# Three 128-row expert lists and four 64-row lists in one static sequence, the last list in a loop, rows picked by matmul

### What is the reference?

```python
def swiglu(x, w1, w3, w2):
    return (jax.nn.silu(x @ w1) * (x @ w3)) @ w2
...
def moe_swiglu(x, w_router, w1, w3, w2):
    ...
    logits = (xf @ w_router).astype(jnp.float32)
    top_vals, top_idx = lax.top_k(logits, TOP_K)
    gates = jax.nn.softmax(top_vals, axis=-1)
...
    def block_fn(args):
        tok, e = args
        xb = xf[tok]
        return (jax.nn.silu(xb @ w1[e]) * (xb @ w3[e])) @ w2[e]
...
    y = y * gate_buf[:, None].astype(y.dtype)
    out = jax.ops.segment_sum(y, tok_buf, num_segments=n)
...
    for i in range(DEPTH_2):
        ...
        h = layer_norm(DEEPNORM_ALPHA * h + mix, ln1_g[i], ln1_b[i])
        j = i // 2
        if i % 2 == 0:
            f = swiglu(h, ffn_w1[j], ffn_w3[j], ffn_w2[j])
        else:
            f = moe_swiglu(h, w_router[j], moe_w1[j], moe_w3[j], moe_w2[j])
        e = jax.nn.sigmoid(h @ ple_gate_w[i] + ple_gate_b[i]) * (p[i] @ ple_w[i])
        h = layer_norm(DEEPNORM_ALPHA * h + f + e, ln2_g[i], ln2_b[i])
```

### Which lines change?

- The experts of ranks 1 and 2 leave the loop and join the static sequence. Its heavy part is now three experts one after the other (ranks 1, 2, then 0), 126 chunks; the 168 chunks of four 64-row lists (ranks 3 to 6) are laid between them: 3 after each 6 heavy chunks at first, 17 after each 6 of the fullest expert. 294 chunks are static.
- The emptiest expert and whatever overflows, in lists of 64 rows, run in a closing loop of at least one trip, with a ring of 7 slots.
- The static ring has 9 slots; a chunk is split 3 places ahead instead of 2.
- Rows are no longer scattered to DRAM and read back: a selection matrix (VectorE compares the row numbers) is multiplied with the tokens on TensorE, so that each list arrives already turned. Four such gathers lie in the static sequence and one in each trip of the loop.
- The outputs' indirect gather moves into the loop.

```diff
-N_SMALL, HALF = 5, P // 2
-LATE_RING, LATE_HI = 8, 4
-MIDS, EXTRAS = 2, 4
...
+HALF = P // 2
+HEAVY_RANKS, N_SMALL, MAX_TRIPS = (1, 2, 0), 4, 5
+MID_STEPS, HEAVY_STEPS, SMALL_STEPS = 2 * E_STEPS, 3 * E_STEPS, N_SMALL * E_STEPS
+LATE_RING, LATE_HI, LOOP_RING, LOOK = 9, 4, 7, 3
+ROW_64, ROW_SMALL, EXTRA_ROW = 3 * P, 3 * P + HALF, 3 * P + HALF * (1 + N_SMALL)
+ID_LOOP, ID_RANK, ID_TRIPS = 0, MAX_TRIPS, MAX_TRIPS + N_EXP - 1
...
+    heavy = []
+    for u in range(HEAVY_STEPS):
+        heavy += [(u, 0), (u, 1)]
+        if 0 < u <= MID_STEPS:
+            heavy += [(u - 1, 4), (u - 1, 5)]
+        heavy += [(u, 2), (u, 3)]
+        if u >= MID_STEPS:
+            heavy += [(u, 4), (u, 5)]
+    after_mid, after_big = (1, 0, 1, 0, 1, 0), (3, 2, 3, 4, 2, 3)
+    order, small, wanted = [], iter(small), 0
+    for u, c in heavy:
+        order.append(("heavy", u, c))
+        if u == 0 and c < 4:
+            continue
+        some = after_mid[c] if u < MID_STEPS else after_big[c]
+        if u < MID_STEPS and u % E_STEPS == E_STEPS - 1 and c == 3:
+            some = 2
+        if u < MID_STEPS and u % E_STEPS == 2 and c == 5:
+            some = 1
+        for _ in range(some):
+            order.extend([s] if (s := next(small, None)) else [])
+    return order + list(small)
...
+HEAVY_TURN_AT = [AT["heavy", u + 1, 0] if u < MID_STEPS else AT["heavy", u, 3] + 2 for u in range(HEAVY_STEPS)]
+GATHERS = ((ROW_64, P), (ROW_SMALL + HALF, P), (ROW_SMALL + 3 * HALF, HALF), (2 * P, P))
+GATHER_AT = (AHEAD - 1, 20, 30, AT["heavy", E_STEPS - 1, 1])
+EVICTED = (2, 4, 5)
...
+            wait(sp, "router_done", 2)
+            trips = sp.value_load(plan_i[0:1, ID_TRIPS:ID_TRIPS + 1], min_val=1, max_val=MAX_TRIPS)
+            with sp.Fori(0, trips) as t:
+                e = sp.value_load(plan_i[0:1, bass.ds(t, 1)], min_val=0, max_val=N_EXP - 1)
+                with sp.Fori(0, E_CHUNKS // LOOP_RING) as r:
+                    for k in range(LOOP_RING):
+                        sp.wait_ge(chunks_used.sem, t * E_CHUNKS + r * LOOP_RING + (N_DENSE + STATIC - LOOP_RING + k + 1))
+                        sp.dma_start(late_raw(loop_place(k)), w_moe[bass.ds(e * E_CHUNKS + r * LOOP_RING + k, 1)]
+                                     .rearrange("a p n -> p (a n)")).then_inc(late_ready(loop_place(k)), 16)
...
-            for dst, blocks in ((xg_rows, range(BLOCKS)), (y_rows, range(Y_ALWAYS, BLOCKS))):
-                for n in blocks:
-                    pool.dma_start(dst[n * P:(n + 1) * P, :].rearrange("(p a) (c n) -> p (a c) n", p=64, n=SEQ),
-                                   many(ncT[64:128, 0:SEQ], 8, 1)).then_inc(moe_dma, 16)
+            for n in range(EXTRA_ROW, Y_ROWS, P):
+                pool.dma_start(y_rows[n:n + P, :].rearrange("(p a) (c n) -> p (a c) n", p=64, n=SEQ),
...
             wait(pool, "places", 3)
-            wait(pool, "ple_done", 20)
-            pool.wait_ge(moe_dma, ZEROED)
-            for n in range(4):
-                pool.indirect_dma_start(xg_rows, bass.IndirectOffsetOnAxis(dest_i[:, n:n + 1], 0), h[:, n % 2, :], None) \
-                    .then_inc(moe_dma, 16)
-            pool.wait_ge(moe_dma, SCATTERED)
             wait(pool, "router_done", 2)
...
+            with pool.Fori(0, trips) as t:
+                wait(pool, "s_y", t + N_SMALL)
+                keep_halves(bass.ds(t * HALF + (EXTRA_ROW - HALF), HALF), y_small)
+                pool.wait_ge(moe_dma, t * 32 + (ZEROED + 16 * (Y_STORES + 2)))
                 S["y_kept"].on(pool.nop())
-
-            with pool.Fori(0, mids) as i:
-                keep_mid(i)
-            keep_mid(mids)
-            for l in range(N_SMALL - 1):
-                wait(pool, "s_y", l + 1)
-                for c in range(2):
-                    pool.dma_start(y_rows[bass.ds(mids * P + (P + HALF + HALF * l), HALF), 512 * c:512 * c + 512],
-                                   ysb[HALF * c:HALF * c + HALF, 0:512]).then_inc(moe_dma, 16)
-                pool.wait_ge(moe_dma, mids * 16 + (SCATTERED + 16 * (2 * l + 3)))
-                S["y_kept"].on(pool.nop())
-            wait(pool, "places", 4)
-            wait(pool, "b_y", 2)
-            pool.dma_start(y_rows[0:P, :], y_big).then_inc(moe_dma, 16)
-            wait(pool, "b_whole", 1)
-            for c in range(2):
-                pool.dma_start(y_rows[bass.ds(mids * P + P, HALF), 512 * c:512 * c + 512],
-                               y_64[HALF * c:HALF * c + HALF, :]).then_inc(moe_dma, 16)
-            pool.wait_ge(moe_dma, mids * 16 + (SCATTERED + 16 * Y_STORES))
-            S["y_kept"].on(pool.nop())
-            for n in range(4):
-                pool.indirect_dma_start(yg[n], None, y_rows, bass.IndirectOffsetOnAxis(from_i[:, n:n + 1], 0)) \
-                    .then_inc(moe_dma, 16)
+                for n in range(4):
+                    pool.indirect_dma_start(yg[n], None, y_rows, bass.IndirectOffsetOnAxis(from_i[:, n:n + 1], 0)) \
+                        .then_inc(tb_in, 16)
+                pool.wait_ge(tb_in, t * 64 + (32 + 64))
...
+            def gather_list(width):
+
+                for k in range(KT):
+                    bank, at_ = (6 + k // 4, k % 4 * P) if width == P else (6, k * HALF)
+                    for j in range(2):
+                        ins = pe.matmul(ps[bank][:, at_:at_ + width], h[:, j, k * P:(k + 1) * P], sel[:, j, 0:width],
+                                        start=j == 0, stop=j == 1, skip_group_check=True)
+                S["p_g"].on(ins)
+
...
-            with pe.Fori(0, mids) as i:
-                mid_list(i)
...
+                x = (xgT, xgR) if d < 0 else big_x
                 wh, wr = late_split(m, 4)
                 for k in range(4):
                     kk = 4 * (c % 2) + k
-                    split_product(ps[4 + c // 2][:, :], (big_x[0][:, kk, :], big_x[1][:, kk, :]),
-                                  (wh[:, k, :], wr[:, k, :]), kk == 0, kk == KT - 1)
-                held = [(c, (wh, wr) if m < AHEAD else in_fours(late_raw(m)))]
-                if d == 0 and c == 0:
-                    first_held.append(held.pop())
-                elif d == 0 and c == 1:
-                    wait(pe, "p_xv", 1)
-                    held.insert(0, first_held.pop())
-                for n, w in held:
+                    ins = split_product(ps[c // 2][:, :], (x[0][:, kk, :], x[1][:, kk, :]), (wh[:, k, :], wr[:, k, :]),
+                                        kk == 0, kk == KT - 1)
+                if d >= 0:
+                    w = late_raw(m).rearrange("p (k n) -> p k n", k=4)
...
+            trips = pe.value_load(plan_i[0:1, ID_TRIPS:ID_TRIPS + 1], min_val=1, max_val=MAX_TRIPS)
+            wait(pe, "b_hT64", E_STEPS)
+            with pe.Fori(0, trips) as t:
+                wait(pe, "x_sel", t + (len(GATHERS) + 1))
+                gather_list(HALF)
+                for n, (j, c) in enumerate(LOOP_ORDER):
+                    step = t * E_STEPS + (SMALL_STEPS + j)
+                    if c == 0:
+                        wait(pe, "s_hT", step)
+                        if j == 0:
+                            wait(pe, "p_xa", t + (EVICTED[2] + 1))
+                    elif c == 4:
+                        wait(pe, "s_hT", step + 1)
+                        if j == 0:
+                            wait(pe, "s_y", t + N_SMALL)
+                    wait_loop(pe, t, n)
+                    if c < 4:
+                        small_first(lambda kk: loop_x[:, kk, :], late_whole(loop_place(n), 4), c)
+                    else:
+                        small_second(hT_small[j % 2], late_whole(loop_place(n), 2), j, c - 4)
+                    if (j, c) == (0, 3):
+                        turn_small(step)
+                    elif c == 4 and j + 1 < E_STEPS:
+                        turn_small(step + 1)
...
+                b = m + LOOK
+                if b in HEAVY_NO and b >= AHEAD:
+                    wait_late(a, b)
+                    a.wait_ge(chunks_used.sem, N_DENSE + HI_SLOT[b][1])
                     S["w_hi"].on(a.activation(late_hi(b), late_raw(b), ACT.Copy))
...
+            def choose(g):
+
+                first, width = GATHERS[g]
+                fin(v.tensor_scalar(in_list[:, :], dest[:, :], -float(first), None, ALU.add))
+                if g:
+                    wait(v, "p_g", g)
+                else:
+                    wait(v, "m_g", 1)
+                for j in range(2):
+                    ins = v.tensor_scalar(sel[:, j, 0:width], iota[:, 0:width], in_list[:, j:j + 1], None, ALU.is_equal)
+                fin(ins)
+                for j in range(2):
+                    ins = v.scalar_tensor_tensor(sel[:, j, 0:width], iota[:, 0:width], in_list[:, 2 + j:3 + j],
+                                                 sel[:, j, 0:width], ALU.is_equal, ALU.add)
+                S["x_sel"].on(ins)
```

More of the change, by code:

```diff
@@ L137 @@
+    return order + list(small)
 ORDER = _merged_order()
 AT = {part: m for m, part in enumerate(ORDER)}
-LAST = len(ORDER) - 1
+STATIC = len(ORDER)
```

(228 more changed lines are left out.)

570 lines of the change are left out of this document (186 added, 384 removed).

### What does the profiler show before the change?

One profiled execution on the slowest core, in us unless ns is written; L12 is line 12 of the kernel. 1 busy time (PEld: TensorE's weight loads), 2 busy tenths in 40 slices (PEclk: granted clock), 3 DMA queues, 4 the chain that ended last, 5 costly groups with the idle time before them and its releaser, 6 DMA issues.

```text
span 1871.8 us, 28142 instructions
## 1 busy us (share of the span) xinstructions
PE 1800.9 (96%) x11305; PEld 1359.7 (73%) x11305; DVE 989.1 (53%) x1143; ACT 778.4 (42%) x997; POOL 161.4 (9%) x139
## 2 busy tenths in 40 slices
PE   9999999999999999999999999999999999999976
PEld 8977898777988999988877788755555555555532
DVE  6877643467766655577779898821212222221102
ACT  7766533445354543435557677611211222121100
POOL 0032020000011400010203100000000000000000
PEclk9999999999999999999999999999999999999999
DMA  6533477514753655566169999999999999999996
GB/s 249 192 113 105 169 281 268 180 48 161 265 178 126 241 182 193 188 223 208 46 239 350 408 388 365 370 364 393 423 424 423 424 423 416 415 423 423 424 424 258
DMA packets 81096, 532.99 MB, mean 285 GB/s; under 512 B 9472, under 2 KB 12800, under 8 KB 20432
## 3 DMA queue, kind: packets, MB, share of 16 engines
q1 hardware_dynamic: 72704, 501.60, 68.7%
q0 software_dynamic: 7664, 28.64, 4.4%
q10 hardware_dynamic: 608, 1.07, 0.2%
HBM read 513.30 MB, written 14.42 MB: 282 GB/s over the span
## 4 chain that ended last, share of the span: by engine, by line
PE 80%; DVE 7%; DMA 7%; ACT 3%; issue 2%; POOL 0%; DVEq 0%; SPq 0%; ACTq 0%
PE bank L800 72%; DMA ring<-in_w_moe 6%; DVE whi L3272 2%; ACT whi L2387 2%; DVE wrest L3024 1%; PE bank L1015 1%; PE bank L1382 1%; DVE wrest L2430 0%; DMA cst<-in_consts 0%; PE bank L1681 0%; PE bank L1018 0%; PE bank L1189 0%; PE bank L1103 0%; PE bank L1133 0%; PE bank L1389 0%
## 5 line engine op out<-in xcount | busy, mean ns | idle before, releaser
L800 PE MATMUL bank<-ring,arena 128*64 128x256 f32 (+1 forms) x2032 | 243.7, 390 | 9.9 <-DMA ring<-in_w_moe 9.9
L800 PEld LDWEIGHTS bank<-ring,arena 128*64 128x64 f32 x2032 | 142.2, 137 | 107.6 <-issue 34.9
L3024 DVE TENSOR_TENSOR wrest<-ring,whi 128x2048 fp32r<-128x2048 f32 x88 | 203.8, 2357 | 20.7 <-ACT whi L2261 18.9
L800 PE MATMUL bank<-hTh,wrest 128*128 128x256 f32 x608 | 171.3, 282 | 0.0
L2261 ACT ACTIVATE whi<-ring 128x2048 fp32r<-128x2048 f32 x84 | 157.1, 1917 | 22.1 <-DMA ring<-in_w_moe 21.0
L3272 DVE TENSOR_TENSOR whi<-ring,whi 128x2048 fp32r<-128x2048 f32 x31 | 71.1, 2292 | 178.2 <-ACT whi L2387 178.2
L3221 DVE TENSOR_TENSOR arena<-arena,bank 128x256 f32<-128x256 f32 x35 | 14.7, 420 | 211.0 <-ACT arena L2333 211.0
L2430 DVE TENSOR_TENSOR wrest<-ring,fhi 128x2048 fp32r<-128x2048 f32 x33 | 76.5, 2317 | 81.9 <-ACT fhi L1838 81.8
L800 PEld LDWEIGHTS bank<-hTh,wrest 128*128 128x128 f32 x608 | 114.9, 189 | 0.0
L800 PE MATMUL bank<-arena 128*64 128x256 f32 (+2 forms) x832 | 104.8, 372 | 3.7 <-DMA arena<-in_w_moe 3.0
L800 PE MATMUL bank<-ring,bvr 128*64 128x512 f32 x432 | 102.6, 598 | 4.6 <-DMA ring<-in_w_moe 4.4
(11 more groups left out here) (550 smaller groups left out, 4125.6 us busy)
## 6 DMA issues: line engine op xcount, KB each, us to landing
ring<-in_w_moe SPq DMA_DIRECT2D x274, 1024.0 KB, 9.5
ring<-in_w_dense SPq DMA_DIRECT2D x135, 1024.0 KB, 5.0
arena<-in_w_moe SPq DMA_DIRECT2D x62, 1024.0 KB, 10.4
row<-in_rows POOLq DMA_DIRECT2D x17, 512.0 KB, 5.5
xg_rows<-ncR POOLq DMA_DIRECT2D x10, 512.0 KB, 22.4
arena<-arena SPq DMA_DIRECT2D x32, 106.5 KB, 4.2
arena<-in_tbias POOLq DMA_DIRECT2D x2, 1536.0 KB, 8.9
y_rows<-ncR POOLq DMA_DIRECT2D x5, 512.0 KB, 40.2
```

What stands on the lines that cost most here:

```text
L800: ins = pe.matmul(out_, lhsT, rhs, start=start, stop=stop, **more)
L3024: S["w_lo"].on(v.tensor_tensor(wrest[:, s, :], ring[:, s, :], whi[:, n % HI_SLOTS, :].bitcast(F32), ALU.subtract))
```

### How fast was the old version?

| what | value |
|---|---|
| time, median of 3 runs | 1874.23 us (1873.33 to 1876.57) |
| the profiled execution | 1873.73 us, span 1871.8 us |
| TensorE busy | 1800.9 us, 96% |
| TensorE weight loads | 1359.7 us, 73% |
| VectorE busy | 989.1 us, 53% |
| ScalarE busy | 778.4 us, 42% |
| GpSimd busy | 161.4 us, 9% |
| weight and row transfers (hardware queue 1) | 501.60 MB, 68.7% of the engines' span |
| rate in the last third | up to 424 GB/s |

### What was predicted before the run?

TensorE was taken to pace the static part: 722 + 12 + 14 + 17 = 765 us, ending at 1727; the loop's transfers end at 1821; tail 16.6 and 2.4 give about 1840, stated as 1836 us, range 1818 to 1860.

### Faster or slower?

| | before | changed |
|---|---|---|
| time, median of 15 runs each | 1875.49 us | 1870.33 us |
| range | 1873.33 to 1877.22 | 1868.08 to 1875.62 |
| profiled execution, span | 1873.73, 1871.8 us | 1875.62, 1873.9 us |
| TensorE busy, 960 to 1853 us | 847.4 us | 865.4 us |

What follows compares the result with a forecast made beforehand.

Steps and rivals of the forecast that it cites:

- Expert weights set the end: Expert weight transfers: 336 chunks took 902 us, where 831 us is enough at 424 GB/s.
- TensorE, not the queue, paces the static part: Static part of the changed kernel: TensorE's work sets its length, 765 us, ending at 1727.
- The price of a heavy chunk: Static heavy chunks on TensorE: 84 at 2.70 us and 42 at 2.8 us.
- upper bound: Light chunks' 1.8 us was called an upper bound, so about 1840 us was lowered to 1836.
- 210 light parts: Light chunks' work on TensorE in the static part: 210 at 1.8 us each.
- Turns and picking: TensorE's turns of the fullest expert 12 us; picking rows 14 us, for four gathers and the loop's.
- Stalls of 17 us in the static part: Static part: TensorE waits 17 us on splits and at the start.
- The rival: Static part: light and heavy chunks wait for each other, 3 us in each of 21 heavy steps; 1899 us; slower 0.06.
- The loop: 94 us forecast: Closing loop: 7 chunks already in the ring, 35 more at 2.47 us, bubble 4, last chunk 4; ends at 1821.
- The end: After the last chunk: a tail of 16.6 us to the span's end; timed runs 2.4 us over the span.

### Why was the prediction wrong?

The forecast was 1836 us, 39 us faster; it is 5 us faster. The main cause: TensorE had almost no time to spare. In the kernel before it was at work for 847 of the 893 us of the experts' part and waited 45; the change removes 17 us of these waits and adds 18 us of work, 16 of them matmuls that pick rows (20.3 us) in place of cheap transposes (4.3 us). The forecast saw that TensorE would set the pace, but priced its work too low: 21 us too little in the static part, and 14 in the loop behind it. Of the median's 5 us gain the profile can't say each part, since its execution of the changed kernel lost up to 5 us to dips of the granted clock (0.79 in three windows of 8 us).

Point by point:

- **"Expert weights set the end", 902 us of transfers where 831 would do: half right, and misleading.** The queue was short of its rate only in the loop of 128-row lists (375 GB/s), and there because TensorE, busy for 249 of 255 us, used the chunks no faster. Mixing light chunks in did relieve the queue: with half of the light products left out the changed kernel took 1833.9 us at 421 GB/s, the kernel before 1867.3. With all products the late part, 419 GB/s before, fell to 399, because TensorE needs 2.67 us per chunk (786 us for 294), more than the 2.47 us in which one arrives at 424 GB/s. With TensorE's work as it is, the 71 us of slack in the queue were not to be had; the bound was TensorE's 45 us of waits.
- **TensorE, not the queue, paces the static part: right.** From 1100 to 1750 us it is busy without a gap, and taking work from it gives time back: 36.5 us for half of the light products, 5.1 and 9.0 us for half and three quarters of the row picking. That the transfers themselves are slower there is refuted: with half of the light products left out the same transfers move 421 GB/s instead of 399.
- **The price of a heavy chunk: the step that failed first.** The forecast took 2.70 us for the chunks of the 128-row lists, from 222 matmul records in 50 us at 12 a chunk. But in each step of six chunks 4 of the 76 records are transposes of the hidden rows; 222 records are 17.5 chunks, 2.85 us each with their transposes. For the heavy chunks of the fullest expert the forecast took 2.80 us, and there its terms don't add up: 34.8 heavy chunks, 208 light parts at 1.8 us and 11 us of turns make 483 us, 15 less than the 497.7 us in which TensorE was busy from 1265 to 1780 us. The trace of before has 37.5 heavy chunks there, 2.97 us each from start to start, and 16 us of turns and transposes. Its light parts did take 1.80 us, so that price was no upper bound from which 4 us could be taken off. Added up from start to start, without waits, the 126 heavy chunks took 367 us in the changed kernel, not 344; in the kernel before the same products had taken 363. So this step misread the trace of before; laying the chunks between light ones added only 4 us. The 210 light parts took the 378 us of the forecast.

Groups of matmuls in the changed kernel's timeline (start us, us, operation): a heavy chunk, then a light one, a turn, two light ones. From start to start this heavy chunk takes 2.99 us and the light one behind it 1.88; why they take more than chunks among their like was not tried:

```profile
1400.04 3.06 PE L817 MATMUL bank<-whi,big_x 128*128 128x512 f32 x12
1403.03 1.95 PE L817 MATMUL bank<-arena 128*64 128x256 f32 x16
1404.91 0.44 PE L1603 MATMUL bank<-cst,arena 128*128 128x128 f32 x2
1405.28 1.94 PE L817 MATMUL bank<-row,bvr 128*64 128x512 f32 x8
1407.05 1.89 PE L817 MATMUL bank<-ring,bvr 128*64 128x512 f32 x8
```

- **Turns and picking: too low.** For turns 12 us were forecast, for the fullest expert alone; all turns of the static part took 20.8. For picking 14 us were forecast with the loop's; it took 15.6 ahead of the loop and 3.8 in it. The estimate went by column count, but a gather of 64 columns cost the same as one of 128 (3.8 us).
- **Stalls of 17 us in the static part: too many.** There are 5. The rival, in which heavy and light chunks wait for each other's steps at 3 us per step, 63 us in all, is refuted by the same figure. In sum the static part took 786 us instead of 765 (367 + 378 + 21 + 15.6 + 5). It started 2 us late and ended at 1750, not 1727.
- **The loop: 94 us forecast, 108 measured.** The forecast had seven of its chunks in the ring when the static part ends; at 1750.1 us two had landed (at 1745.1 and 1749.8 us), since the first was issued at 1739.5. From the eighth issue to the last landing, 1756.8 to 1856.3 us, 99.5 us pass where 87 were forecast. The queue moved 41 MB there at 412 GB/s, while 35 chunks are 36.7 MB: first chunks still under way, and the indirect gather of the lists' outputs, share it. TensorE's own work in front, 6.7 us from the static part's end to that issue, isn't what sets the length: with three quarters of the picking left out it was 4.0 us, and the loop took 108.1 us again. The pause of 8 us ahead of the loop's first transfer explains little: with the first seven transfers let go earlier the loop took 105.7 us, and the time, 1869.2 us, can't be told from the changed kernel's.
- **The end.** The tail behind the last chunk was 15.7 us, where 16.6 were forecast. The last product ended at 1858 us, 37 later than the 1821 of the forecast: 21 of the static part, 2 of its start and 14 of the loop. With the 4 us that were taken off, less the 5 by which the profiled execution lies above the median and 2 of smaller terms, these are the 34 us between 1836 and 1870.

On the queue's rate the Trainium skill, "DMA: Bandwidth & Descriptors", section "Where 436 GB/s comes from", puts the ports' ceiling at 435 GB/s but says that for reads from memory the memory's side, some 358, binds. The 424 GB/s here, held over hundreds of microseconds, with this one core at work, agree with the ceiling and not with the 358; the measurement decides.

### What carries over to other kernels?

Before two stages with different limits are merged, add up each engine's work and waits over both: while its work stays what it is, the merger can't end sooner than the engine with the largest sum, here TensorE with 847 of 893 us, whatever slack the queue shows in one stage. Check the price of each kind of work by adding all of it up to the busy time of the same row: here 15 us were missing. Work that is moved onto that engine (rows picked by matmul instead of by transfers) is paid nearly at its full price even if it frees another: of 11.5 us of picking taken away in the static part 9.0 came back. And a queue whose busy share is 1.00 isn't thereby the limit: compare its bytes per second with its best stretch (here 399 against 424 GB/s).

### What was not expected of the hardware?

A gather of 64 columns costs TensorE what one of 128 does. Both in the changed kernel's timeline, 32 records each:

```profile
1120.44 3.73 PE L1584 MATMUL bank<-arena,h 128*128 128x128 f32 x32
...
1750.06 3.79 PE L1584 MATMUL bank<-arena,h 128*128 128x64 f32 x32
```

The weight loads fit it: they are busy for 19.7 us beside the 20.3 us of these matmuls. The tokens' blocks of 128 x 128 are the stationary operand, which is loaded anew for each matmul at either width, and the selection matrix streams past.

```profile
L1584 PEld LDWEIGHTS bank<-arena,h 128*128 128x128 f32 x160 | 19.7, 203 | 5.2 <-DVE arena L3110 3.2 <-issue 2.0
```

The Trainium skill, "TensorE: Matmul & The Clock Gate", section "LDWEIGHTS (loading the stationary operand)", says that a load's time goes by its columns, about 107 ns for 128. The trace agrees in kind, a tenth above that figure: 117 to 118 ns from one record to the next at either width (3.73 and 3.79 us for 32). That the loads set this pace is argued from these figures, and that the selection matrix as the stationary operand would be cheaper was not tried.
